# Block 1 of a two-block transformer layer: input and memory-key weights as split halves on an activation that is not normalised, two scanned planes summed by TensorE

**Trace summary.** One profiled execution on the slowest core, in us unless ns is written; L12 is line 12 of the kernel. 1 busy time (PEld: TensorE's weight loads), 2 busy tenths in 40 slices (PEclk: granted clock), 3 DMA queues, 4 the chain that ended last, 5 costly groups with the idle time before them and its releaser, 6 DMA issues.

```text
span 759.9 us, 10714 instructions; the slowest of 8 cores (746.5 to 759.9 us)
## 1 busy us (share of the span) xinstructions
PE 666.2 (88%) x4363; PEld 517.5 (68%) x4363; DVE 490.8 (65%) x799; ACT 311.9 (41%) x445; POOL 84.9 (11%) x137
## 2 busy tenths in 40 slices
PE   6999989999998899999999999997699886185666
PEld 4848757779896698888889999875497642011113
DVE  4999999648643486798888534649673224754443
ACT  4541318785442565655556343466253010200001
POOL 1300002110000003000000000531100002153310
PEclk9999999999999999999999999999798895589998
DMA  8916678357467434454554542537736788999991
GB/s 249 323 59 221 196 234 257 132 191 230 166 189 232 157 116 162 173 210 171 193 196 172 201 154 56 166 112 233 241 151 226 271 268 304 316 300 326 322 365 72
DMA packets 23663, 157.97 MB, mean 208 GB/s; under 512 B 2752, under 2 KB 3008, under 8 KB 6208
## 3 DMA queue, kind: packets, MB, share of 16 engines
q1 hardware_dynamic: 17280, 113.01, 43.9%
q0 software_dynamic: 6192, 44.04, 17.3%
q10 hardware_dynamic: 144, 0.26, 0.1%
HBM read 157.17 MB, written 0.13 MB: 207 GB/s over the span
## 4 chain that ended last, share of the span: by engine, by line
PE 62%; DVE 18%; DMA 13%; issue 4%; ACT 3%; SPq 0%; POOL 0%; DVEq 0%; POOLq 0%; ACTq 0%
PE ps L475 61%; DMA big<-in_peer_uv,big 8%; DVE big L1487 3%; DMA big<-in_w_own 2%; DMA ring<-in_peer_wq 2%; DVE big L1512 1%; DVE big L1394 1%; DMA x<-in_x 1%; DVE big L1470 1%; ACT L2201 1%; DVE big L1524 0%; DVE hh L1418 0%; DVE hh L1462 0%; DVE hh L1813 0%; ACT big L2196 0%
## 5 line engine op out<-in xcount | busy, mean ns | idle before, releaser
L475 PE MATMUL ps<-big 128*128 128x128 f32 (+11 forms) x760 | 147.2, 400 | 58.5 <-DVE big L2165 41.4
L475 PEld LDWEIGHTS ps<-big 128*128 128x128 f32 (+4 forms) x760 | 76.4, 163 | 128.9 <-DVE big L2165 52.5
L475 PE MATMUL ps<-split_ffn_h,split_ffn_w 128*128 128x256 f32 (+1 forms) x720 | 124.0, 334 | 0.0
L475 PEld LDWEIGHTS ps<-split_ffn_h,split_ffn_w 128*128 128x128 f32 x720 | 109.3, 190 | 14.6 <-issue 0.4
L1695 DVE TENSOR_TENSOR split_ffn_w<-ring,split_ffn_w 128x2048 fp32r<-128x2048 f32 x33 | 75.7, 2294 | 28.0 <-ACT split_ffn_w L2434 28.0
L2434 ACT ACTIVATE split_ffn_w<-ring 128x2048 fp32r<-128x2048 f32 x33 | 63.0, 1909 | 28.6 <-PE ps L475 28.6
L2205 ACT ACTIVATE big<-ps 128x512 f32<-128x512 f32 (+3 forms) x47 | 24.7, 544 | 104.3 <-PE ps L475 77.7
L2157 DVE SCALAR_TENSOR_TENSOR big<-big 128x1024 f32<-128x1024 f32 x32 | 39.1, 1224 | 42.1 <-DMA big<-in_peer_uv,big 42.1
L475 PE MATMUL ps<-split_hid_high,split_ffn_w 128*128 128x256 f32 x352 | 64.0, 283 | 0.0
L475 PE MATMUL ps<-hh,ring 128*128 128x256 f32 x256 | 56.6, 380 | 0.0
L475 PEld LDWEIGHTS ps<-split_hid_high,split_ffn_w 128*128 128x128 f32 x352 | 55.1, 192 | 0.0
(11 more groups left out here) (406 smaller groups left out, 987.0 us busy)
## 6 DMA issues: line engine op xcount, KB each, us to landing
ring<-in_w_mod SPq DMA_DIRECT2D x24, 1024.0 KB, 7.7
ring<-in_ffn_in SPq DMA_DIRECT2D x22, 1024.0 KB, 6.0
ring<-in_ffn_out SPq DMA_DIRECT2D x11, 1024.0 KB, 5.9
ring<-in_peer_wq SPq DMA_DIRECT2D x8, 1024.0 KB, 12.3
ring<-in_w_in SPq DMA_DIRECT2D x7, 1024.0 KB, 15.3
big<-in_w_own POOLq DMA_DIRECT2D x8, 896.0 KB, 8.1
ring<-in_w_out SPq DMA_DIRECT2D x5, 1024.0 KB, 8.5
ring<-in_xa_wk SPq DMA_DIRECT2D x4, 1024.0 KB, 5.1
```

The lines of the kernel that those rows point to most:

```text
L475: return nc.tensor.matmul(out, lhsT, rhs, start=start, stop=stop, skip_group_check=True)
```

**Old kernel.**

- time, median of 3 runs: 761.74 us (761.54 to 762.62)
- profiled execution, its own time: 762.35 us
- its span on the slowest core: 759.9 us (cores 746.5 to 759.9)
- PE busy: 666.2 us (88%), 4363 instructions
- DVE busy: 490.8 us (65%), 799 instructions
- ACT busy: 311.9 us (41%), 445 instructions
- POOL busy: 84.9 us (11%)
- DMA: 157.97 MB, mean 208 GB/s
- chain that ended last: PE 62%, DVE 18%, DMA 13%, issue 4%, ACT 3%

**Computes.**

```python
def rms_norm(x, g):
    return x * rsqrt(mean(x * x) + EPS) * g

h = rms_norm(x, norm_mix_g)
p = h @ w_in
q = rms_norm(p[..., :s1] by head, sb_q_norm_g)
k = rms_norm(p[..., s1:s2] by head, sb_k_norm_g)
v = p[..., s2:s3]
o_sb = stick_breaking_attention(q, k, v)
o_conv = conformer_conv(p[..., s3:s4], ...)      # a * sigmoid(b), 31 taps, layer norm, silu, product
o_ssm = s5_ssm(p[..., s4:], ...)
# in s5_ssm:
_, _, xr, xi = lax.associative_scan(combine, (a_r, a_i, bu_r, bu_i), axis=1)
y = einsum(xr, c_re) - einsum(xi, c_im)
# in the memory attention, with hm = rms_norm(mem, norm_mem_g):
k = rms_norm((hm @ wk) by head, k_g)
v = hm @ wv
```

**Change tried.** The input items (`w_in` for convolution, state branch, queries and keys, `w_in_v` for values) and the first two memory-key items become split halves like the later ones, so that the split items number 29 instead of 18. Their activation is `x` times its gain, without the factor of each token: ScalarE makes its high half, VectorE the low half. The factor is applied behind the product: on the two convolution halves and on `u` by VectorE, on the values by ScalarE with a column of factors per token that TensorE turns. Queries, keys and memory keys are normalised by head anyway, and there the small constant in the root is scaled by the token's mean square, added by TensorE as "floor" products. The memory is split without being normalised. The two planes behind the scan that VectorE combined with a subtraction and an addition are given to TensorE as four products instead of two. GpSimd's rounding of the angles goes to ScalarE, and its two large memsets to GpSimd. The diff, cut:

```diff
-FIRST_HIGH = (30720, 24576, 18432, 11520, 13568, 3328)
+FIRST_HIGH = (30720, 24576, 18432, 11520, 13568, 3328, 20480)
+EARLY, MIDDLE = (0, 1, 2, 0, 1, 6, 0, 1, 0, 1, 0, 1), 25
...
+        def high_home(n):
+
+            return EARLY[n] if n < len(EARLY) else n % 3 if n < MIDDLE else 3 + (n - MIDDLE) % 3
+
         def first_tiles(n):
 
             at = first_items[n]
-            high = first_high[n % 3 if n < 14 else 3 + (n - 14) % 3]
+            high = first_high[high_home(n)]
...
-            def scaled(k):
-                pe.wait_ge(flag("x_scaled"), k + 1)
-                return xg[:, k, :]
-
-            project("u", ("dve",), "w_in", 8, scaled)
-            project("conv_b", ("act",), "w_in", 7, arriving("h_mix"))
+            def branch(key, i, *takers):
+
+                project_split(key, takers, "w_in", i, xg_high, xg_low, ("xg_high", range(1, KD + 1)) if i == 7 else None,
+                              lambda: pe.wait_ge(flag("xg_low"), KD))
+
+            branch("conv_b", 7, "dve")
+            branch("conv_a", 6, "dve")
+            branch("u", 8, "dve")
             pe.wait_ge(flag("squares_ready"), 1)
...
-            conv_bank = ahead_of(0)
-            w = weights("w_in", 6).rearrange("p (m k c) -> p m k c", m=2, k=KD)
-
-            def half_conv(m):
-
-                for k in range(KD):
-                    last = mm(conv_bank[:, m * T:(m + 1) * T], w[:, m, k, :], h[:, k, :], k == 0, k == KD - 1)
-                return last
-
...
-            last = half_conv(1)
-            plan.add("conv_a", ("dve",))
-            assert ps[:, plan.bank["conv_a"], :] == conv_bank
-            plan.turn[0] += 1
-            last.then_inc(made, 1)
-            release()
...
+            branch(("qk", 0), 0, "act")
...
-            wv = [weights("w_in_v", i).rearrange("p (k n) -> p k n", k=4) for i in range(2)]
             for c in range(NS):
-                if c == NS // 2:
-                    tokens(("v", 0), ("act",), wv, h, 0)
                 bank = begin(("bu", c), "act")
                 rows = slice(32 * (c % 4), 32 * (c % 4) + 32)
                 for i in range(2):
                     last = mm(bank[:, i * T:(i + 1) * T], bb_t[rows, i, c // 4, :], u[rows, c // 4, :])
                 last.then_inc(made, 1)
-            tokens(("v", 1), ("act",), wv, h, 1)
+
+            def token_scales(key, taker, row, ready):
+
+                pe.wait_ge(flag(ready), 1)
+                bank = begin(key, taker)
+                for b in range(TB):
+                    last = mm(bank[:, b:b + 1], row[:, b * P:(b + 1) * P], ident[:, 0:1])
+                last.then_inc(made, 1)
+
+            token_scales("x_col", "act", std[:, 0, 0:T], "x_inverse")
+            for i in range(1, 4):
+                branch(("qk", i), i, "act")
+            token_scales("mem_col", "act", mean_mem, "mem_mean_ready")
+            sum_bank = begin("qk_sum", "act")
+            pe.wait_ge(flag("squares_ready"), 2)
+            for c in range(8):
+                j, half = c % 4, c // 4
+                mm(sum_bank[32 * j:32 * j + 32, half * T:(half + 1) * T], pair1[:, 48:80], sq[:, c, :], c < 4, False)
+                last = mm(sum_bank[32 * j:32 * j + 32, half * T:(half + 1) * T], floors[:, 0, :], mean_x, False, c >= 4)
+            last.then_inc(made, 1)
+            wv = [first_weights("w_in_v", i) for i in range(2)]
+            for b in range(TB):
+                bank = begin(("v", b), "act")
+                at = slice(b * P, (b + 1) * P)
+                for t, (act_, which) in enumerate(((xg_high, 1), (xg_high, 2), (xg_low, 1))):
+                    for k in range(KD):
+                        if b == 0 and k % 4 == 0 and t < 2:
+                            pe.wait_ge(first_split if t else first_high_ready, wv[k // 4][0] + 1)
+                        w = wv[k // 4][which].rearrange("p (k n) -> p k n", k=4)
+                        last = mm(bank, act_[:, k, at], w[:, k % 4, :], t == 0 and k == 0, t == 2 and k == KD - 1)
+                last.then_inc(made, 1)
+            for w in wv:
+                first_made[w[0]] = plan.count
             release()
 
             def conv_mean():
                 pe.wait_ge(flag("taps_done"), 2 * CW)
                 total("ln_mean", [conv[:, i, :] for i in range(2)], takers=("dve",))
 
-            for i in range(4):
-                project(("qk", i), ("act",), "w_in", i, hk)
-                if i == 1:
-                    conv_mean()
+            conv_mean()
 
             def mem_keys(i):
-                if i < 2:
-                    project(("xk", i), ("act",), "xa_wk", i, ok)
-                else:
-                    if i == 2:
-                        pe.wait_ge(flag("memory_split"), 1)
-                    project_split(("xk", i), ("act",), "xa_wk", i, memory_high, memory_low, None,
-                                  lambda: pe.wait_ge(flag("memory_split"), 2))
+                if i == 0:
+                    pe.wait_ge(flag("memory_split"), KD)
+                project_split(("xk", i), ("act",), "xa_wk", i, memory_high, memory_low, None,
+                              lambda: pe.wait_ge(flag("memory_split"), 2 * KD))
...
-            pe.wait_ge(flag("squares_ready"), 2)
-            bank = begin("qk_sum", "act")
-            for c in range(8):
-                j, half = c % 4, c // 4
-                last = mm(bank[32 * j:32 * j + 32, half * T:(half + 1) * T], pair1[:, 48:80], sq[:, c, :])
-            last.then_inc(made, 1)
...
-            pe.wait_ge(flag("other_ready"), 1)
             mem_keys(0)
             conv_spread()
             mem_keys(1)
             mod_items(3)
-            pe.wait_ge(flag("states_ready"), 1)
+            pe.wait_ge(flag("states_ready"), 4)
             bank = begin("ssm_y", "dve")
             for c in range(NS):
                 rows = slice(32 * (c % 4), 32 * (c % 4) + 32)
                 out = bank[rows, (c // 4) * T:(c // 4 + 1) * T]
                 mm(out, cc[:, 0, c, :], bu[:, 0, c, :], True, False)
-                last = mm(out, cc[:, 2, c, :], bu[:, 1, c, :], False, True)
+                mm(out, cc[:, 1, c, :], trig[:, 1, c, :], False, False)
+                mm(out, cc[:, 2, c, :], bu[:, 1, c, :], False, False)
+                last = mm(out, cc[:, 2, c, :], trig[:, 0, c, :], False, True)
...
-            v.memset(bb.rearrange("p i a c h -> p (i a c h)"), 0.0)
-            v.memset(cc.rearrange("p i c h -> p (i c h)"), 0.0).then_inc(flag("turn_ready"), 1)
+            v.tensor_copy(s_fr, s_si).then_inc(flag("turn_ready"), 1)
+
+            def first_low(*ns):
+
+                for n in ns:
+                    _, raw_, high, low = first_tiles(n)
+                    s.wait("weights_rounded", n + 1)
+                    v.tensor_tensor(low, raw_, high.bitcast(F32), ALU.subtract).then_inc(flag("weights_split"), 1)
 
             for k in range(KD):
-                s.wait(f"x_loaded{k // 2}", 16)
-                v.tensor_scalar(xg[:, k, :], x[:, k, :], col("mix_g", k), None, ALU.mult).then_inc(flag("x_scaled"), 1)
-            mix_r = r = reciprocal_std("mix_sum")
-            for k in range(KD):
-                v.scalar_tensor_tensor(h[:, k, :], x[:, k, :], col("mix_g", k), r, ALU.mult, ALU.mult)\
-                    .then_inc(flag("h_mix"), 1)
+                s.wait("xg_high", k + 1)
+                v.scalar_tensor_tensor(xg_low[:, k, :], x[:, k, :], col("mix_g", k), xg_high[:, k, :].bitcast(F32),
+                                       ALU.mult, ALU.subtract).then_inc(flag("xg_low"), 1)
+            first_low(0)
+            s.after("mix_sum", "act")
+            mix_r = std[:, 0, 0:T]
+            v.reciprocal(mix_r, mix_r).then_inc(flag("x_inverse"), 1)
+            s.wait("x_inverse")
+            both_r = mix_r.unsqueeze(1).broadcast_to([P, 2, T])
+            first_low(1)
+            bank = s.product("conv_b")
+            s.took("conv_b", v.tensor_tensor(glu_e, bank.rearrange("p (a t) -> p a t", a=2), both_r, ALU.mult))
+            first_low(2)
...
-            def normed(key, src, dst, gain, at):
-                r = reciprocal_std(key, T, at)
-                for k in range(KD):
-                    last = v.scalar_tensor_tensor(dst[:, k, :], src[:, k, :], col(gain, k), r, ALU.mult, ALU.mult)
-                return last
-
-            bank = s.product("u")
-            s.took("u", v.tensor_tensor(u, bank.rearrange("p (a t) -> p a t", a=2),
-                                        mix_r.unsqueeze(1).broadcast_to([P, 2, T]), ALU.mult))
-            s.wait("turns_rounded", 2)
-            for i in range(2):
-                v.tensor_tensor(trig[:, i], trig[:, i], rot[:, i], ALU.subtract).then_inc(flag("turns_ready"), 1)
-
-            s.after("conv_b", "act")
+            first_low(3)
+            s.wait("glu_gate")
+            link(v.tensor_tensor(glu_e, glu_e, both_r, ALU.mult))
             bank = s.product("conv_a")
```

(176 more changed lines are left out.)

58 lines of the change are left out of this document (28 added, 30 removed).

**After the run.** The kernel now needs 5.4% more time.

| | before | after |
|---|---|---|
| time, median | 762.32 us | 801.99 us |
| ratio to before, 95% interval | | 1.0538 (1.0511 to 1.0565) |
| profiled execution, its own time; span of the slowest core | 762.35; 759.9 us | 802.24; 800.1 us |
| PE busy; DVE busy; ACT busy | 666.2; 490.8; 311.9 us | 669.8; 499.4; 341.2 us |
| median granted TensorE clock of the two dies | 0.962, 0.959 | 0.940, 0.931 |

The change costs 5.4%, some 41 us. The ratio compares undisturbed executions, while the medians in the table also count a few slower ones, so their difference is 39.7 us. No engine has that much more work: TensorE is busy for 3.6 us more, VectorE for 8.6, and ScalarE, busy for only 43% of the span, for 29.3. The start of the stick-breaking scores moved by 40.7 us, and the profiled execution as a whole by 39.9.

What follows compares the result with a forecast made beforehand. Up to the scores VectorE, almost alone until 116.35 us, and a nearly full TensorE share the limit. Scores 28 us later, near 144 us, less 3 us for work already done, gave 786 us, range 770 to 797.

Steps and rivals of the forecast that it cites:

- Products of a split item, 6.3 us instead of 7.1: On TensorE, an item as split halves takes 48 records of 131 ns, 6.3 us, against 32 float32 records, 7.1 us.
- saving of about 6 us on TensorE: Over 11 items TensorE saves about 9 us, of which extra floor and plane products take back some 3 us.
- Low halves 2.3 us each: VectorE makes a low half per item as a tile-wide subtraction, 2.3 us; nine before the scanned states, 21 us.
- The four tiny VectorE operations of 1.75 us become short: Four tiny VectorE operations of 1.75 us coincide with GpSimd's rounding; dropping that rounding saves about 6 us.
- States at about 112 us: The scanned states, ready at 107.4 us before, come at about 112, with some waiting for the first rounded weights.
- First keys at 124 us: TensorE's first memory keys wait for low weights (114 us) and the low activation (121.5), and end at 124.
- Second keys directly behind the first: In TensorE's in-order queue the second memory keys, 6.3 us, stand behind the first and ahead of the scores.
- Three modulation items of about 2 us each: Behind the memory keys on TensorE, ahead of the scores, stand three modulation items of about 2 us each.
- State outputs 4 us: The state outputs on TensorE, behind the modulation items and ahead of the scores, take 4 us.
- Head factors with their scaling, 2 us: The last term ahead of the scores: head factors with their scaling take 2 us, so scores begin near 144.
- I take back 3 us for work already done: Behind the scores nearly all of the 28 us delay stays; 3 us are taken back for work already done.
- The way to the other side: VectorE's low halves fit its early idle time, memory keys don't stall: 756 us; faster by over 0.2% had chance 0.1.

**Why the prediction was wrong: the right chain, with wrong terms in it.**

Right was the direction and the mechanism of the delay: VectorE gets low halves, and their place holds TensorE up at the first memory keys. Forecast were 786 us, 24 more, in a range of 770 to 797; measured 801.99, 40 more.

**What failed.** The forecast let the scanned states come at about 112 us, "with some waiting" for the first rounded weights. VectorE's work up to there was forecast well: the terms named add up to 2.4 us more, and it was busy for 2.5 us more (98.6 against 96.1). But the waiting was put at some 2 us, and VectorE's idle time grew by 9.2 us (20.5 against 11.3), so the states came at 119.1. Further terms were too small: TensorE's clock behind its long wait, the state outputs, the gap ahead of the second keys and the last stretch ahead of the scores. One was too large, the modulation items, and hid part of it.

**The main cause of the outcome is shown: the attention scores start late because TensorE waits for low halves that VectorE makes late in its queue.** TensorE takes its instructions in order and stood 21.5 us in the middle of the first memory keys, whose low weights VectorE made only when the scanned states were done, with everything ahead of the scores queued behind. With the keys' and the memory's low halves moved ahead of the scans, and nothing else but the matching rounding and drain on ScalarE, the ratio to before fell from 1.0538 to 1.0337, about 15 of the 41 us, with the same work on every engine. That is the largest part that one edit shows. The further parts, each by a run that adds to the last: issuing the state-output products so that neighbours write different groups of 32 columns gave 0.75%, about 5.7 us (1.0262). Leaving out the nine low halves of the input and value items and VectorE's waits ahead of them, with the order of TensorE and of the keys' low halves changed to suit, gave 1.07%, about 8 us (1.0155); how much of it is the order is not shown. The last 1.55%, about 12 us, was not separated. In that last kernel it lies ahead of the first keys, which begin at 103.3 us instead of 88.0. That the memory's high half now waits for the values is read from the trace alone.

Point by point, with the start of the scores forecast near 144 us and measured at 157.1:

- **Products of a split item, 6.3 us instead of 7.1: held, and even 5.8 at full clock.** But the saving of about 6 us on TensorE, after 3 us for extra products, did not come: up to the scores TensorE was busy for 108.8 us instead of 105.6. The 11 items saved 3.7 us, as some ran at half the clock, and the added products cost more.
- **Low halves 2.3 us each: held**, 11 of them took 25.2 us.
- **The four tiny VectorE operations of 1.75 us become short: held.** Without GpSimd's rounding beside them the same 128 x 8 operation takes 0.17 us, and the 128 x 128 one 0.29 instead of 1.88. In the kernel before, four GpSimd passes of 1.9 us each ran from 22.7 to 30.5 us, exactly there, and each of the four operations ended within 0.2 us of the end of a pass. The Trainium skill, SBUF — State Buffer, section SBUF: two separate sides, says that the two engines share a port pair that one instruction holds whole; the traces agree.
- **States at about 112 us: missed, 119.1**, the step above. Up to 49.5 us VectorE waited 11.8 us for ScalarE's roundings; ScalarE had taken over GpSimd's angle rounding and had the memory's squares besides. But these waits are not the limit alone. Moving three of the roundings forward left the ratio at 1.0536, as the next rounding's wait took the gain. Leaving the nine low halves out without touching the order gave only 5.5 us (1.0465). VectorE and ScalarE are nearly even there, and a sum over one of them undercounts both.
- **First keys at 124 us: missed, 131.7.** Of the 7.7 us, 6.4 are the low activation, ready at 127.9 instead of 121.5, which is the late states. The rest is TensorE's clock: 1.2 GHz (granted clock 0.50) after it had stood idle, and the last 16 records took 3.8 us instead of 2.1. I had written of the wait and not of what it does to the clock.
- **Second keys directly behind the first: missed by 2.6 us.** They took the 6.3 us forecast, but ScalarE rounds their item only after it has drained the first keys. A sum for the convolution stands in that gap too, 1.8 us, and was not in the forecast.
- **Three modulation items of about 2 us each: missed the other way, 2.6 us for all three.** They are 24 records in 2.78 us, in the kernel before as well; I had counted 16 records to an item instead of 8. The fourth such item took 1.0 us instead of 2. Together that is 4.4 us too much.
- **State outputs 4 us: missed, about 8.** I doubled the time for twice as many records. Four products in a row went into the same 32 columns and took 123 ns a record against 62 before. So handing the planes to TensorE saved VectorE 4.6 us and cost TensorE 6.
- **Head factors with their scaling, 2 us: missed, 5.0.** It was 5.5 us in the kernel before, from 110.8 to 116.35. The 4.4 us too much at the modulation items more than cover the 3.0 us missing here, which is luck.
- **"I take back 3 us for work already done": missed.** The scores are 40.7 us late and the end 39.9. TensorE was no faster behind that point: 643.5 us from the scores to the end before, 643.0 after.
- **The way to the other side**, 756 us by low halves in early idle time and no stall at the keys, did not happen. Even with TensorE's stall at the first keys down from 21.5 to 3.4 us the kernel took 783.55 us, 3.4% above before.

A later theory of mine, that the split of the nine input items holds the rest, fell in its first form: with these items in plain float32 and the keys' low halves ahead of the scans the ratio was still 1.0291. VectorE then waited 11.5 us for the sum for the convolution's mean. Only when that sum also stood earlier on TensorE, with the state-output products issued in turn, did it come to 1.0156. An order tuned for one balance hides what the other would bring.

**What to carry to other kernels.**

Where an in-order engine needs a small product of another one, ask at what place in the other's queue it is made: here 7.6 us of VectorE work (the low halves of two key items and of the memory) behind the states instead of ahead of the scans cost 15 us. An exchange of matmul time for split weights must count the preparation on the other engines, and their waits for each other: here VectorE's work grew by 2.5 us and its idle time by 9.2. When the removal of work brings little, look at the next wait before you acquit the work. Count the records of an item in the trace before you price it: eight were taken for sixteen here.

**What the runs showed of the hardware.**

- Float32 products that write 32 columns each took 123 ns a record with four products in a row into one group (7.50 us for 61), 62 ns with two in a row (1.98 us for 32, kernel before) and 57 ns with the groups in turn (3.64 us for 64), all at full clock. With nothing changed but the order, and half the clock at the start, 64 records went from 9.8 to 5.5 us. The Trainium skill, TensorEngine Tiling (Array Packing), section Key Properties, says that different tiles work in parallel; the runs agree, and in them the order of issue decided how much. Why two in a row are nearly as fast as one was not tried.
- TensorE's granted clock was 0.50 from 102 to 130 us, while it stood idle and in the first 8.5 us after it had begun to work again; 16 records took 3.78 us there and 2.08 to 2.17 at full clock.
- Beside a GpSimd pass over 128 x 2048 elements, a VectorE operation with two inputs of 128 x 8 took 1.74 to 1.83 us; without it, 0.17 us. Of the same kind, one that began between two passes took 0.17 us as well.
